# Decoder layer on one core: where the weight splits, the merge product and the Silu stand in the order of ScalarE and VectorE

## What was changed

Four pieces of order, no arithmetic. In the attention stage, steps 8 and later, `hi_a` on ScalarE goes from behind the units' work to ahead of it, and on VectorE `lo_a` and `merge_mul` go from behind the units to ahead of them. In the linear attention of heads 2 to 4, `act_silu` goes from the end of step 3 to the end of step 2. In all its heads `lo_tile` of step 4 goes ahead of that step's jobs on VectorE.

```diff
@@ ScalarE, attention, step s, behind the gbuf copy and its store @@
-                if s < 8:
-                    for k in HI_A.get(s, []):
-                        hi_a(k % 4, 2 * h + k // 4 + 2)
+                for k in HI_A.get(s, []):
+                    hi_a(k % 4, 2 * h + k // 4 + 2)
                 if 2 <= s < 10:
...
@@ ScalarE, attention, end of step s @@
-                if s >= 8:
-                    for k in HI_A.get(s, []):
-                        hi_a(k % 4, 2 * h + k // 4 + 2)
...
@@ ScalarE, linear attention @@
-                if tail and s == 3:
+                if tail and s == 2:
                     act_silu(h - 1)
...
@@ VectorE, attention @@
                 if s < 8:
                     qk_norm(s)
                     rope(s)
-                for j in UNITS_AT.get(s, []):
-                    dve_unit(j)
-                if s >= 8:
+                else:
                     for k in HI_A.get(s, []):
                         lo_a(A0 + TA * h + k, k % 4)
                     if behind and s in MUL_AT:
                         merge_mul(h - 1, MUL_AT[s])
+                for j in UNITS_AT.get(s, []):
+                    dve_unit(j)
...
@@ VectorE, linear attention @@
-                los = HI_B.get(k, []) if xh == 0 else []
-                if s != 4:
-                    for n in los:
+                if xh == 0:
+                    for n in HI_B.get(k, []):
                         lo_tile(B0 + TB * h + n, n)
...
-                if s == 4:
-                    for n in los:
-                        lo_tile(B0 + TB * h + n, n)
```

## The computation

```python
proj = rmsnorm(x, norm1) @ w_in                  # q|k|v of A, q|k|v|gate|low-rank gate of B, two merge gates
qa = apply_rope(rmsnorm(qa, qn_a), cos, sin) * HEAD_DIM_A ** -0.5
oa = dilated_attention(qa, ka, va)               # 3 groups per kv head, joined by their denominators
ob = gla(qb, kb, vb, log_a)                      # S_t = diag(a_t) S_{t-1} + k_t^T v_t ;  o_t = q_t S_t
ob = rmsnorm(ob, gn_b) * silu(rb)
y = sigmoid(ga) * (oa @ w_proj_a) + sigmoid(gb) * (ob @ w_proj_b)
x = x + y @ w_out
x = x + (silu(h2 @ w_ffn_gate) * (h2 @ w_ffn_up)) @ w_ffn_down
```

## Baseline

| what | value |
|---|---|
| device time, median of 3 runs | 1835.97 us (1835.86 to 1837.18) |
| the profiled execution | 1835.86 us, of it a span of 1834.2 us |
| mean granted TensorE clock | 0.995 of full speed |
| TensorE, VectorE, ScalarE, GpSimd busy | 97%, 59%, 38%, 26% of the span |
| attention stage, steps 0 to 15 of 4 heads | about 82 to 557 us, 118 us a head |
| linear attention, 4 heads | about 557 to 940 us, 97 us a head |
| DMA | 106 GB/s of HBM traffic over the span |

### Profiler output for the unedited kernel

The page is one execution under the profiler, slowest core; times in us unless marked ns, Lnnn a source line. Parts: engine busy times, 40 slices in busy tenths (PEclk is TensorE's granted clock), DMA queues, the critical chain, the costliest instruction groups (busy, mean ns, idle before and its releaser), DMA issues. The chain is left out here.

```text
span 1834.2 us, 27056 instructions
## 1 busy us (share of the span) xinstructions
PE 1785.1 (97%) x9188; PEld 1517.1 (83%) x9188; DVE 1083.7 (59%) x1928; ACT 702.2 (38%) x1598; POOL 482.7 (26%) x578
## 2 busy tenths in 40 slices
PE   6999999999999999999989999989999999999999
PEld 6888888888888889898967888868888888878887
DVE  4352553644637758484956455695555555566776
ACT  5233343343334344453543223453333333344443
POOL 3010001101116242332411000016655566420220
PEclk9999999999999999999999999999999999999999
DMA  7212321423122101111136233313233232288664
GB/s 207 77 51 64 96 73 65 126 63 110 57 75 84 51 24 60 33 57 29 71 95 218 81 92 103 128 63 109 86 113 110 97 109 87 86 291 311 234 228 169
DMA packets 169294, 196.35 MB, mean 107 GB/s; under 512 B 9552, under 2 KB 119472, under 8 KB 168704
## 3 DMA queue, kind: packets, MB, share of 16 engines
q1 hardware_dynamic: 156816, 163.13, 27.8%
q0 software_dynamic: 6128, 21.74, 3.6%
q10 hardware_dynamic: 6272, 10.49, 1.5%
HBM read 150.88 MB, written 44.45 MB: 106 GB/s over the span
## 5 line engine op out<-in xcount | busy, mean ns | idle before, releaser
L2244 PE MATMUL bank<-act_hi,w_hi 128*128 128x512 f32 x568 | 228.6, 402 | 3.8 <-DVE act_lo L1878 3.6
L2246 PE MATMUL bank<-act_hi,w_lo 128*128 128x512 f32 x568 | 222.5, 392 | 0.0
L2245 PE MATMUL bank<-act_lo,w_hi 128*128 128x512 f32 x568 | 221.8, 391 | 0.0
L2244 PE MATMUL bank<-ca,wq 128*128 128x512 f32 x528 | 206.9, 392 | 6.5 <-DVE wq L1989 4.1
L2246 PE MATMUL bank<-ca,wq 128*128 128x512 f32 x528 | 206.0, 390 | 0.0
L2245 PE MATMUL bank<-ca,wq 128*128 128x512 f32 x528 | 206.0, 390 | 0.0
L2244 PE MATMUL bank<-w_hi,act_hi 128*128 128x256 f32 (+1 forms) x576 | 180.7, 314 | 2.2 <-DVE act_lo L1557 2.2
L2246 PE MATMUL bank<-w_hi,act_lo 128*128 128x256 f32 (+1 forms) x576 | 177.4, 308 | 0.0
L2245 PE MATMUL bank<-w_lo,act_hi 128*128 128x256 f32 (+1 forms) x576 | 177.4, 308 | 0.0
L2244 PEld LDWEIGHTS bank<-act_hi,w_hi 128*128 128x128 f32 x568 | 107.3, 189 | 27.5 <-DVE act_lo L1878 4.8
L2246 PEld LDWEIGHTS bank<-act_hi,w_lo 128*128 128x128 f32 x568 | 106.9, 188 | 23.0
(11 more groups left out here) (357 smaller groups left out, 4217.6 us busy)
## 6 DMA issues: line engine op xcount, KB each, us to landing
w_raw<-in_w_in SPq DMA_DIRECT2D x60, 512.0 KB, 4.3
rawd<-in_w_ffn_down SPq DMA_DIRECT2D x99, 256.0 KB, 5.1
rx<-y_scratch SPq DMA_DIRECT2D x77, 256.0 KB, 4.5
wr<-in_w_ffn_gate SPq DMA_DIRECT2D x11, 1024.0 KB, 5.4
wr<-in_w_ffn_up SPq DMA_DIRECT2D x11, 1024.0 KB, 5.4
y_scratch<-sq SPq DMA_DIRECT2D x11, 1024.0 KB, 4.3
y_scratch<-yq SPq DMA_DIRECT2D x33, 256.0 KB, 2.0
gate_scratch<-gbuf ACTq DMA_DIRECT2D x32, 256.0 KB, 2.0
```

What stands on the lines that cost most here:

```text
L2244: pe.matmul(ps, lhs_hi, rhs_hi, start=first, stop=False, skip_group_check=onto)
L2245: pe.matmul(ps, lhs_hi, rhs_lo, start=False, stop=False, skip_group_check=onto)
L2246: return pe.matmul(ps, lhs_lo, rhs_hi, start=False, stop=last, skip_group_check=onto)
```

## Timing with the edit

Slower: a run takes 1.6% more time than it did.

The changed kernel takes 1864.89 us, the median of four runs (1861.71 to 1868.87), beside 1835.91 (1833.23 to 1837.18) for the kernel before on the same chip: ratio 1.0161, 95% interval 1.0135 to 1.0186. It is 29 us slower.

What follows compares the result with a forecast made beforehand. The prediction took TensorE, busy 97% of the 1834.2 us span, as the bound. Its terms 16.0 + 5.8 + 0 + 1.6 = 23.4 us on 1835.86 gave 1859, with own range 1850 to 1864 (chance 0.75) and wider range 1848 to 1868.

Steps and rivals of the forecast that it cites:

- Part 1: Attention heads, steps 10, 11, 13, 14: TensorE waits 0.1, 0.4, 1.5, 2.0 us longer; 4.0 a head, 16.0 in four.
- The chain forecast at 2.68 us: Attention: from the end of the gbuf copy through w_hi and w_lo to the unit's first VectorE instruction, 2.68 us.
- The two pieces of step 14: Attention step 14: TensorE stands about 1.7 us, works 0.4, stands 0.9; 2.6 us of waiting in two pieces.
- Step 8 and the merge products: Attention: step 8's late work ends under TensorE's next stream, merge multiplications of steps 9 and 12 fill idle time; no cost.
- ScalarE's idle time ahead of a gbuf: Attention: ScalarE idles 3.08 us or more ahead of each gbuf, so each step starts clean and the four terms add.
- Part 2: Linear attention, heads 2 to 4: 1.5 us at obn's transpose, 1.2 at the mask, 0.8 back; 1.9 a head, 5.8 in three.
- the 8 us: Linear heads 2 to 4: extra cost if table switches took 2.66 us and the Silu block 7.2; left out of the sum.
- The first linear head: Only w_lo moves; second group waits about 1.1 us, absorbed in the 2.97 us stop at the fourth group: 0.
- Part 3: Clock falls from TensorE's stops in attention step 14: one of 1.6 us taken in four heads, bounds 0 and 6.4.
- rival A: Larger loss: clock falls in all four attention heads (4.8 more), late third linear group (up to 8 more); 1864 to 1872; chance 0.15.
- B: No effect: waits on attention copies have slack, or Silu block and w_lo sit in idle time; 1836, within 3; chance 0.05.
- C: Faster: linear attention's 0.81 and 2.97 us waits go, and the clock's 1.6; 7.0 less, 1829; chance 0.05.

Runs made afterwards that it cites:

- e4_lo4: Kernel before with only the weight split of step 4 moved ahead of that step's VectorE jobs, all four linear heads; 1842.57 us, ratio 1.0045.
- e12_hi_first: e4_lo4 with, in heads 2 to 4, ScalarE's rounding of that tile (w_hi) put ahead of the Silu block; 1836.86 us, ratio 1.0006 against the kernel before.
- e9_lin_later: Kernel before with gate and merge products moved from step 4 to 6 on VectorE, and two GpSimd jobs later, in the linear attention; 1828.35 us, ratio 0.9956.
- e1_attn: Kernel before with the attention part of the change alone, linear attention as before; 1860.76 us, ratio 1.0121.
- e2_linear: Kernel before with the linear part alone: Silu one step earlier in heads 2 to 4, step 4's split earlier in all; 1841.33 us, ratio 1.0030.
- e5_no1314: Changed kernel with attention steps 13 and 14 put back to their old order; 1843.25 us, ratio 1.0038 against the kernel before.
- e7_s14: Kernel before with step 14 of the attention alone changed (w_hi ahead of pt copies, w_lo ahead of u copies); 1846.52 us, ratio 1.0062.

## Review

### Why the prediction was right where it was, and where not

The direction was right, and so was the mechanism of the waits; the size was 5.9 us low, 1859 for 1864.89, as far as the traces show because of the clock. Against the first traced execution (1860.7) the forecast (1859.3 before rounding) is only 1.4 low, and that is partly luck: the clock cost 2.9 more than forecast in the attention (4.5 for 1.6) and the waits 1.0 more, while 1.6 came back in the first linear head and 0.9 outside the two stages, none of which was forecast. The other 4.2 lie in timed executions without a trace; in the second traced one (1863.43) the falls in the attention are worth 5.9, that is 4.3 more than forecast. By its steps:

- **Part 1, the waits.** Forecast 0.1, 0.4, 1.5, 2.0; measured 0.2, 0.4, 1.5, 2.1 in every head without a fall; 16.8 for 16.0. The chain forecast at 2.68 us is 2.62 in the kernel after. The two pieces of step 14, forecast 2.6 us, are 1.73 + 0.97 = 2.7. Step 8 and the merge products cost nothing, as said. ScalarE's idle time ahead of a gbuf was put at 3.08 us or more everywhere; it is 2.10 in step 9 and 2.97 in step 12, and nothing hangs on that.
- **Part 2, heads 2 to 4.** Forecast 1.5 at the transpose, 1.2 at the mask, 0.8 back, 1.9 a head; measured, by the starts of TensorE's products, 1.5, 1.3 (and twice 0.1), 1.0 back, 2.0 a head; the waits in the rows are 1.37 and 1.03, with 0.81 gone. The sum holds, but its reason was incomplete: it took for granted that w_hi of the tile is there in time. That is true only because the Silu block moved too; `e4_lo4` and `e12_hi_first` show the dependence. The block costs 1.6 a head alone. The table loads show 1.28 each and no gap. The Trainium skill (ScalarE: Activation LUTs, What ACT_TABLE_LOAD costs) gives 2.66 us for a switch with its drain; the 8 us that the prediction estimated from that figure are not there.
- **The first linear head.** Forecast 0. The second group waits 1.31 (forecast 1.1), and this was taken back as said, but in two places: the third group's wait of 0.55 is gone and the fourth's stop fell from 2.97 to 2.45, 0.5 shorter and not the 1 that was forecast. Beyond that, the fall behind the stop was missing in both profiles of the changed kernel, -1.6.
- **Part 3, the clock, is the step that failed.** I took one fall of 1.6 us in the four attention heads. The profiled executions of the changed kernel have two and three, worth 4.5 and 5.9 us, the attention half alone four, worth 7.6. My size of one fall came from the shorter kind: some are 1.4 to 1.6 us, others 2.8 to 2.9, where the clock is at 0.5 for about twice as long. I had bounded the part at 6.4, which the attention half alone exceeded, and then gave it a value near the low end with the argument that step 14 has work between its two stops. No row of the kernel before showed such a pair of stops, so nothing supported the low end.
- **The range.** By its own words (each term off by a third, no clock fall or three) the forecast's range ends at 1836 + 21.8 + 7.3 + 4.8 = 1870 and not at 1864; the lower end, 1850, comes out.
- **The rivals.** The first half of rival A, more falls, happened in part: two and three in the traced executions, not four. The median lies in its 1864 to 1872 and 0.9 above the forecast's own range, so by the number alone A was nearer. Its second half, a late third group, did not: no such wait is in the list. Without any fall in the attention the changed kernel would, as an estimate, be near its quickest run, 1857.33 at clock 0.996; 1836 + 16.8 + 6.0 - 1.6 = 1857.2. B and C had nothing behind them, but C named the right lever: `e9_lin_later` gains 7.7 us at those very waits, by taking work away from in front of VectorE's mask instead of adding to it.

### What to carry to other kernels

Where a bound engine waits for a short copy, price a long preparatory instruction put ahead of that copy by the whole chain (producer on the other engine, then this one, then what is queued behind), and read it off aligned rows; that was good to 0.1 us a step here. Compare the starts of the waiting products, and not the idle times alone: these leave out 0.1 to 0.3 us at each stop here. Ask of each instruction moved ahead not only who stands behind it, but when its own input is made. Where new stops of 1 to 3 us appear on TensorE, count the clock with a fall in each as one end of the range, at the price of the longer kind (here 2.9 us), and let the forecast lie in the middle, not at the end without falls. Of the four attention heads, two to four had a fall in the four profiles with these stops.

### What the runs showed of the hardware

- The same program can have a different number of clock falls from execution to execution: two in the attention heads of the first profile of the changed kernel, three in the second, at other places. The nine timed runs of its two series span 1857.33 to 1868.87, the shortest at a mean clock of 0.996 and the longest at 0.989. One stop of 1.32 us (head 4, step 13) was followed by a fall to 0.50 in the first profile; the pair 1.73 and 0.97 was followed by none in head 2 of the same profile.
- The length of a stop does not decide it alone. Behind the first linear head's stop the fall came with 2.97 us (the kernel before, and `e1_attn` 24.4 us later in time) and with 2.5 (`e2_linear`, `e5_no1314`); it did not come with 2.98 (`e7_s14`) and 2.45 and 2.47 (the changed kernel, twice). In `e4_lo4` the same stop of 2.63 stands in three heads of one execution, with a fall behind the first alone. What decides it stays open.
- A stop costs TensorE a little more than the idle time in its row: 0.97 us for a wait of 0.81 in the linear attention.
- Two table loads around a Silu took 1.28 us each, with at most 0.02 us between each of them, the Silu and the next instruction.
